# Head outputs turned in free columns of score banks, and retention's weights laid out in long runs

### What is the reference?

```python
# layer 0: retention, then a gated ConvFFN; layer 1: differential attention, then a ConvFFN
# x (8, 2048, 1024); every branch is x = x + rms_norm(h, g)
def retention(xn, w_in, w_out):
    proj = xn @ w_in                      # 1024 x 6144: 4 heads of q 256, k 256, v 512, g 512
    q, k, v, g = split(proj)
    ...                                   # rotary; per chunk of 128: masked inner + decayed state
    return (silu(g) * rms_norm(out)) @ w_out

def diff_attention(xn, k_sh, v_sh, w_q, ...):      # 8 heads, two maps of 64 each
    p = softmax(causal(q @ k))            # for both maps
    a = p[:, :, 0] - lam * p[:, :, 1]
    o = rms_norm(a @ v, subln_g) * (1.0 - lambda_init)
    return o.reshape(B, S, H * 2 * d) @ w_out
```

### What was edited?

Three things. (1) A head output of ranges 0 to 2 is turned as part of a later step's scores: the second block on the diagonal uses only columns 128 to 511 of its two banks, and the four transposes go into the first 128 columns of both. The host step is the first such step at least 8 steps after the head's last one: three heads later, so 21 of the 32 outputs have one. ScalarE empties those columns into `oT` right after that step's exponential, and the scores two steps later wait for it too. The last three outputs of range 2 are turned in bank 7 from the ninth step of range 3 on; range 3 stays as it was. (2) Retention's weights are laid out on the host by head, so that every partition reads one run: 2048 numbers for queries, 2048 for keys, 4096 each for values and gates; the buffers are split accordingly. (3) Head 0's loads of values and gates wait until the first range of x has landed. One semaphore now counts both first tables.

```diff
-    a_w_in = din("a_w_in", [1024, 6144])
+    a_w_in = din("a_w_in", [H_RET, 128, 12288])
...
+        def load(w, h, o, n, e):
+            pool.dma_start(out=w.rearrange("p a b -> p (a b)"), in_=a_w_in[h][:, o:o + n]).then_inc(*e.inc(h))
+
         def load_wq(h):
-            pool.dma_start(out=wqk[:, :, 0:256], in_=a_w_in[:, h * 256:(h + 1) * 256].rearrange("(c p) n -> p c n", p=128)).then_inc(*e_wq.inc(h))
+            load(wq, h, 0, 2048, e_wq)
...
         def load_wvg(h):
...
+            load(wv[h % 2], h, 4096, 4096, e_wv[h % 2])
+            load(wg[h % 2], h, 8192, 4096, e_wg[h % 2])
...
         load_wq(0)
         load_wk(0)
+
+        pool.wait_ge(e_xs[0].sem, e_xs[0][0])
         load_wvg(0)
...
-    TURN = {i + (5, 7, 7, 9)[UNITS[n][0]]: n for i, n in END.items()}
+    HOST = {}
+    for i, n in END.items():
+        host = [k for k, (r, h, kb) in enumerate(STEPS) if kb == 4 * r + 1 and r < 3 and k >= i + 8 and k not in HOST]
+        if host:
+            HOST[host[0]] = n
+
+    TURN = {}
+    for i, n in END.items():
+        if n not in HOST.values():
+            TURN[max([i + 9, FIRST[3] + 9] + [k + 2 for k in TURN])] = n
...
@@ scores(i), TensorE
                 pe.wait_ge(t_p.sem, t_p[i - 2])
+                if i - 2 in HOST:
+                    pe.wait_ge(t_oTa.sem, t_oTa[HOST[i - 2]])
...
+            if i in HOST:
+                u = HOST[i]
+                pe.wait_ge(t_on.sem, t_on[u])
+                for q in range(4):
+                    mm = pe.transpose(PS(i % 2 * 2 + q // 2).bitcast(BF16)[:, q % 2 * 128:(q % 2 + 1) * 128], onb[u % 3][:, q, :], ident_bf)
             mm.then_inc(*t_st.inc(i))
...
@@ ScalarE
+        def turned(i):
+
+            r, h = UNITS[HOST[i]]
+            act.wait_ge(b_lam.sem, b_lam["gsub"])
+            act.mul(out=oT[r][:, h, :].rearrange("p (a b) -> p a b", a=2),
+                    in_=psum[:, i % 2 * 1024:i % 2 * 1024 + 1024].bitcast(BF16).rearrange("p (a b) -> p a b", a=2)[:, :, 0:256], mul=gsub).then_inc(*t_oTa.inc(HOST[i]))
...
             if i + 2 < NSTEP:
                 weights(i + 2)
+                if i + 2 in HOST:
+                    turned(i + 2)
```

More of the change, by code:

```diff
@@ L123, in build @@
     xn = [buf(f"xn{r}", O + r * 8 * KB, [8, 512], BF16) for r in range(NR)]
-    wqk = buf("wqk", O + 32 * KB, [8, 512], BF16)
-    wvg = [buf(f"wvg{i}", O + 40 * KB + i * 16 * KB, [8, 1024], BF16) for i in range(2)]
+    wq = buf("wq", O + 32 * KB, [8, 256], BF16)
+    wk = buf("wk", O + 36 * KB, [8, 256], BF16)
+    wv = [buf(f"wv{i}", O + 40 * KB + i * 16 * KB, [8, 512], BF16) for i in range(2)]
+    wg = [buf(f"wg{i}", O + 48 * KB + i * 16 * KB, [8, 512], BF16) for i in range(2)]
     QKB = [O + 72 * KB + i * 8 * KB for i in range(2)]
@@ L161, in build @@
     e_wo = [dma_ev(f"wout{i}_in", ["in"]) for i in range(2)]
-    e_cs = [dma_ev(f"cossin{i}_in", ["in"]) for i in range(2)]
-    e_rtab = dma_ev("rtab_in", ["in"])
+    e_cs = [dma_ev("tables_in", ["cossin", "rtab"]), dma_ev("cossin1_in", ["in"])]
     e_wq = dma_ev("wq_in", range(4))
@@ L227, in A_sp @@
         sp.dma_start(out=xs[0], in_=xT_v[:, :, 0:512]).then_inc(*e_xs[0].inc(0))
-        sp.dma_start(out=cossin[:, :, 0:512], in_=cs_v[:, :, 0:512]).then_inc(*e_cs[0].inc("in"))
-        sp.dma_start(out=rtab, in_=rtab_d.rearrange("p (a b) -> p a b", a=4)[:, :, 0:256]).then_inc(*e_rtab.inc("in"))
+        sp.dma_start(out=cossin[:, :, 0:512], in_=cs_v[:, :, 0:512]).then_inc(*e_cs[0].inc("cossin"))
+        sp.dma_start(out=rtab, in_=rtab_d.rearrange("p (a b) -> p a b", a=4)[:, :, 0:256]).then_inc(*e_cs[0].inc("rtab"))
         sp.wait_ge(e_wg[0].sem, e_wg[0][0])
@@ L240, in A_pool @@
         pool.dma_start(out=cmat, in_=cmat_d.rearrange("p (a b) -> p a b", a=4)).then_inc(*e_cmat.inc("in"))
+        def load(w, h, o, n, e):
+            pool.dma_start(out=w.rearrange("p a b -> p (a b)"), in_=a_w_in[h][:, o:o + n]).then_inc(*e.inc(h))
         def load_wq(h):
-            pool.dma_start(out=wqk[:, :, 0:256], in_=a_w_in[:, h * 256:(h + 1) * 256].rearrange("(c p) n -> p c n", p=128)).then_inc(*e_wq.inc(h))
+            load(wq, h, 0, 2048, e_wq)
         def load_wk(h):
-            pool.dma_start(out=wqk[:, :, 256:512], in_=a_w_in[:, 1024 + h * 256:1024 + (h + 1) * 256].rearrange("(c p) n -> p c n", p=128)).then_inc(*e_wk.inc(h))
+            load(wk, h, 2048, 2048, e_wk)
         def load_wvg(h):
-            w = wvg[h % 2]
-            pool.dma_start(out=w[:, :, 0:512], in_=a_w_in[:, 2048 + h * 512:2048 + (h + 1) * 512].rearrange("(c p) n -> p c n", p=128)).then_inc(*e_wv[h % 2].inc(h))
-            pool.dma_start(out=w[:, :, 512:1024], in_=a_w_in[:, 4096 + h * 512:4096 + (h + 1) * 512].rearrange("(c p) n -> p c n", p=128)).then_inc(*e_wg[h % 2].inc(h))
+            load(wv[h % 2], h, 4096, 4096, e_wv[h % 2])
+            load(wg[h % 2], h, 8192, 4096, e_wg[h % 2])
         def load_wout(i):
@@ L331, in qk @@
                     pe.wait_ge(a_xn.sem, a_xn[r, kc])
-                m = pe.matmul(PS(qk_bank(u, dc)), lhsT=wqk[:, kc, dc * 128:(dc + 1) * 128], rhs=xn[r][:, kc, :], start=(kc == 0), stop=(kc == 7))
+                m = pe.matmul(PS(qk_bank(u, dc)), lhsT=(wq, wk)[dc // 2][:, kc, dc % 2 * 128:(dc % 2 + 1) * 128], rhs=xn[r][:, kc, :], start=(kc == 0), stop=(kc == 7))
             m.then_inc(*a_qk.inc((u, dc)))
@@ L343, in vg @@
             for kc in range(8):
-                m = pe.matmul(PS(0), lhsT=xn[r][:, kc, tk], rhs=w[:, kc, 0:512], start=(kc == 0), stop=(kc == 7))
+                m = pe.matmul(PS(0), lhsT=xn[r][:, kc, tk], rhs=wv[h % 2][:, kc, :], start=(kc == 0), stop=(kc == 7))
             m.then_inc(*a_v.inc(i))
@@ L350, in vg @@
             for kc in range(8):
-                m = pe.matmul(PS(1), lhsT=xn[r][:, kc, tk], rhs=w[:, kc, 512:1024], start=(kc == 0), stop=(kc == 7))
+                m = pe.matmul(PS(1), lhsT=xn[r][:, kc, tk], rhs=wg[h % 2][:, kc, :], start=(kc == 0), stop=(kc == 7))
             m.then_inc(*a_g.inc(i))
@@ L630, in A_dve @@
             normed(0, c)
-        dve.wait_ge(e_cs[0].sem, e_cs[0]["in"])
-        dve.wait_ge(e_rtab.sem, e_rtab["in"])
+        dve.wait_ge(e_cs[0].sem, e_cs[0].total)
         rotate(0, 0)
@@ L1453, in build @@
     t_on = ev("t_on", NU)
-    t_tr = ev("t_tr", NU)
-    t_oT = ev("t_oT", NU)
+    t_tr = ev("t_tr", [u for u in NU if u not in HOST.values()])
+    t_oT = ev("t_oT", [u for u in NU if u not in HOST.values()])
+    t_oTa = ev("t_oTa", HOST.values())
     def evicted(eng, k):
@@ L1470, in turn_bank, with was_turned @@
         return 7 if u + 1 < len(UNITS) else 6
+    def was_turned(eng, u):
+        host = [i for i, n in HOST.items() if n == u]
+        if host:
+            eng.wait_ge(t_st.sem, t_st[host[0]])
+        else:
+            eng.wait_ge(t_tr.sem, t_tr[u])
     def per_query(v):
@@ L1830, in normed @@
             if u >= 3:
-                dve.wait_ge(t_tr.sem, t_tr[u - 3])
+                was_turned(dve, u - 3)
             dve.tensor_tensor(out=onb[u % 3], in0=of32, in1=per_query(rsb), op=ALU.mult).then_inc(*t_on.inc(u))
@@ L1863, in At_end @@
         eng.wait_ge(t_oT.sem, t_oT.total)
+        eng.wait_ge(t_oTa.sem, t_oTa.total)
     C = Post("c", hbb, sqc, rstd_c, 4, 8)
@@ L1883, in C_pe @@
         pe.wait_ge(t_oT.sem, t_oT[last - 1])
+        pe.wait_ge(t_oTa.sem, t_oTa.total)
         for r in RNG:
@@ L1993, in _const_tables, with _lay_in @@
     return cm.reshape(128, 512), cs.reshape(128, 2 * T), rt.reshape(128, 4 * 640), kdec
+def _lay_in(w):
+    out = []
+    for h in range(4):
+        parts = [w[:, o + h * n:o + (h + 1) * n] for o, n in ((0, 256), (1024, 256), (2048, 512), (4096, 512))]
+        out.append(np.concatenate([p.reshape(8, 128, -1).transpose(1, 0, 2).reshape(128, -1) for p in parts], axis=1))
+    return np.ascontiguousarray(np.stack(out))
 def _lay_up(w):
@@ L2031, in make_in_maps @@
     shared = {
-        "a_w_in": np.ascontiguousarray(g("a_w_in")[0]), "a_w_out": np.ascontiguousarray(g("a_w_out")[0]),
+        "a_w_in": _lay_in(g("a_w_in")[0]), "a_w_out": np.ascontiguousarray(g("a_w_out")[0]),
         "w_kv": np.ascontiguousarray(g("w_kv")), "b_w_q": np.ascontiguousarray(g("b_w_q")[0]),
```

### What does the profiler show before the change?

The page is one execution under the profiler, slowest core; times in us unless marked ns, Lnnn a source line. Parts: engine busy times, 40 slices in busy tenths (PEclk is TensorE's granted clock), DMA queues, the critical chain, the costliest instruction groups (busy, mean ns, idle before and its releaser), DMA issues.

```text
span 2169.6 us, 35441 instructions; the slowest of 8 cores (2149.2 to 2169.6 us)
## 1 busy us (share of the span) xinstructions
PE 2018.6 (93%) x11293; PEld 962.2 (44%) x11484; DVE 1289.3 (59%) x1991; ACT 1125.6 (52%) x1642; POOL 577.7 (27%) x510
## 2 busy tenths in 40 slices
PE   4889999999999999999998888999998999999995
PEld 1334444444444444444443444555643444444442
DVE  3566666661549763798364665534346876469823
ACT  2655555555445543444444455668966554444431
POOL 2211111110315330453140211112123443035313
PEclk8999999999999999999999999999998999999998
DMA  8403130222124453354491000002051344534542
GB/s 178 132 11 49 14 46 11 49 40 69 64 63 76 81 96 70 81 116 84 80 154 42 1 1 1 2 2 40 2 167 28 59 78 74 92 88 92 107 94 78
DMA packets 70259, 141.76 MB, mean 65 GB/s; under 512 B 3136, under 2 KB 30528, under 8 KB 70080
## 3 DMA queue, kind: packets, MB, share of 16 engines
q0 software_dynamic: 47696, 94.51, 26.3%
q1 hardware_dynamic: 22384, 44.96, 6.1%
HBM read 217.19 MB, written 16.78 MB: 108 GB/s over the span
## 4 chain that ended last, share of the span: by engine, by line
PE 79%; DVE 6%; DMA 5%; issue 5%; ACT 2%; POOL 2%; DVEq 0%; POOLq 0%; another core or an unknown queue 0%; ACTq 0%; SPq 0%
PE psum L1076 23%; PE psum L1085 13%; PE psum L713 7%; PE psum L1627 5%; PE psum L344 4%; PE psum L351 4%; PE psum L332 4%; PE psum L1597 3%; PE psum L1567 2%; PE psum L1561 2%; PE psum L1553 2%; DMA wvg<-a_w_in 2%; DMA wd<-w_down 2%; DMA wu<-w_up 1%; PE psum L387 1%
## 5 line engine op out<-in xcount | busy, mean ns | idle before, releaser
L1076 PE MATMUL psum<-xnh,wu 128*128 128x512 bf16 x2760 | 606.1, 379 | 6.5 <-DMA wu<-w_up 3.6
L1076 PEld LDWEIGHTS psum<-xnh,wu 128*128 128x128 bf16 x2816 | 275.3, 98 | 336.3 <-issue 5.3
L1719 ACT ACTIVATE pT<-psum 128x1024 bf16<-128x1024 f32 (+1 forms) x288 | 266.0, 985 | 62.5 <-PE psum L1597 39.0
L1284 DVE SCALAR_TENSOR_TENSOR acc<-psum,small,acc 128x1023 f32<-128x1023 f32 x176 | 225.5, 1281 | 79.2 <-ACT acc L1179 70.0
L1085 PE MATMUL psum<-mT,wd 128*128 128x512 bf16 x1164 | 262.4, 383 | 10.2 <-DMA wd<-w_down 9.0
L1179 ACT ACTIVATE acc<-psum,small 128x1022 f32<-128x1022 f32 (+1 forms) x176 | 211.3, 1203 | 109.3 <-PE psum L1076 86.7
L1024 POOL TENSOR_TENSOR mT<-sgf,acc 128x1024 bf16<-128x1024 bf16 x88 | 194.4, 2209 | 273.8 <-DVE acc L1287 273.8
L1287 DVE SCALAR_TENSOR_TENSOR acc<-psum,small,acc 128x1022 f32<-128x1022 f32 x176 | 225.5, 1281 | 19.1 <-DVE acc L1284 0.9
L1085 PEld LDWEIGHTS psum<-mT,wd 128*128 128x128 bf16 x1188 | 116.9, 99 | 152.9 <-issue 16.8
L1627 PE MATMUL psum<-vaug,pT 128*128 128x129 bf16 x2112 | 172.2, 222 | 2.0 <-DVE accs L1797 1.5
L610 DVE SCALAR_TENSOR_TENSOR Sf<-Sf,psum 128x512 f32<-128x512 f32 x112 | 76.7, 687 | 120.2 <-PE psum L397 115.9
(11 more groups left out here) (163 smaller groups left out, 2672.0 us busy)
## 6 DMA issues: line engine op xcount, KB each, us to landing
wu<-w_up POOLq DMA_DIRECT2D x88, 512.0 KB, 5.8
wd<-w_down POOLq DMA_DIRECT2D x27, 704.0 KB, 7.8
xs<-xT SPq DMA_DIRECT2D x8, 2048.0 KB, 10.2
wvg<-a_w_in POOLq DMA_DIRECT2D x8, 1024.0 KB, 14.1
x_spill<-x SPq DMA_DIRECT2D x4, 2048.0 KB, 13.5
x<-x_spill SPq DMA_DIRECT2D x4, 2048.0 KB, 22.8
wqk<-a_w_in POOLq DMA_DIRECT2D x8, 512.0 KB, 6.3
wout<-a_w_out POOLq DMA_DIRECT2D x2, 2048.0 KB, 15.8
```

Source lines behind the costliest of these rows:

```text
L1076: m = pe.matmul(PS(bb + rr), lhsT=self.wu[ws][:, kc, j * 128:(j + 1) * 128], rhs=self.xnh[:, kc, rr * 512:(rr + 1) * 512], start=(kc == 0) ...
L1284: dve.scalar_tensor_tensor(out=acc[:, 1:1024], in0=h[:, 0:1023], scalar=self.cw(1, fcj), in1=acc[:, 1:1024], op0=ALU.mult, op1=ALU.add).th ...
L1719: act.activation(out=pT[i % 3][:, :, c0:512], in_=psum[:, i % 2 * 1024:i % 2 * 1024 + 1024].rearrange("p (a b) -> p a b", a=2)[:, :, c0:51 ...
```

### How fast was the old version?

| | |
|---|---|
| median of 3 runs | 2171.29 us |
| profiled execution, its time | 2171.13 us |
| its span, slowest core (all cores: 2149.2 to 2169.6) | 2169.6 us |
| TensorE busy | 2018.6 us (93%) |
| VectorE busy | 1289.3 us (59%) |
| ScalarE busy | 1125.6 us (52%) |
| GpSimd busy | 577.7 us (27%) |
| chain that ended last: TensorE / VectorE / DMA / issue / ScalarE | 79% / 6% / 5% / 5% / 2% |
| attention's scores (first to last start) | 1155.7 to 1592.2 us |

### What happened to the run time?

Change in run time: -0.91%.

The kernel takes 2151.51 us after the change (median of 4 runs, 2148.09 to 2153.94), against 2171.23 us before, measured beside it: a ratio of 0.9909 (95% interval 0.9888 to 0.9929), 19.7 us less. Executions in which the clock of one die fell and the time grew by some per cent are left out of every median here; of the runs after the change that is one, 2232.09 us, of the kernel that turns late in bank 7.

The account below looks back on a forecast made before the run. The prediction took DMA to bound the start and TensorE attention's first three ranges. From 2171.3 us it subtracted 6 for the start and 16 for attention, giving 2149 us, range 2139 to 2162.

Parts of the forecast that it names:

- TensorE's waits around the turn would fall away: Attention's first three ranges: nearly all 20.4 us go, 15.9 of projections waiting for VectorE and 4.5 of turns for input.
- only 16 of the 20.4 us of waits would be gained, with 4 us given back: Attention: 4 us lost to new waits in the dense stretch and for three turns moved into the last range, leaving 16.
- the nearest row: Attention: profile row used to put each new ScalarE eviction at 0.586 us, 12.3 us for 21 turns.
- the start would give 6 us: Start: gates' weights land at 33 to 38 us, the second x moves equally; 4 to 8 us come off, 6 taken.
- the way to a slower kernel: ScalarE's 12.3 us delay score banks and long packets crowd x by some 10 us: about 2173 us; slower given 0.04.

### Why was the prediction right in the total and off in both terms?

The time was forecast as 2149 us (2139 to 2162), faster; it is 2151.5 us. The main cause of the 19.7 us is attention: a turned head output no longer takes the bank through which the next range's projections go. With attention's part of the change alone and the old loads of retention, the kernel takes 2151.83 us, within 0.4 us of the time with everything; first to last scores fall from 436.9 to 415.3 us there (medians of the cores).

- **That TensorE's waits around the turn would fall away: right.** Before the change projections waited 15.9 us for VectorE to empty the turned output, and the turns 4.5 us for their input; after it neither wait is in the trace. Two thirds of attention's gain belong to the shared bank: with the outputs turned in the same late steps, but in the bank of the projections, attention took 430.1 us, 15.0 us more than after the change, and the kernel 2166.95 us. One third, 436.9 - 430.1 = 6.8 us, belongs to turning later, when the normalised output has long been there. On a core with the same clock in all three kernels (0.99) the two parts are 13.4 and 7.9 us.
- **That only 16 of the 20.4 us of waits would be gained, with 4 us given back: this term was too small.** ScalarE's eviction of a turned output took 682 ns, not the 586 ns of the nearest row, 14.3 us in all; but TensorE waited only 2.0 us for it, in seven places. Attention gave 21.8 us. Two things put it above the named waits. A sixth wait for the normalised output, 2.5 us, lay behind the window that was read, so 22.9 us of waits went, not 20.4. And on that core with the same clock the idle time fell by 17.3 us, but the busy time for the same matmuls fell too, by 4.0 us (404.9 to 400.9); part of that is stalls recorded as busy, by an estimate 0.16 us for each wait behind a turn, and the rest is open.
- **That the start would give 6 us: this is the term that failed.** It took the earlier issue of the second x as a gain on the chain, with TensorE idle for that load. The issue did come earlier, 37.62 instead of 41.67 us on the slowest cores (35.2 to 37.6 us instead of 38.0 to 42.1 on all). But TensorE had idled only 0.9 to 5.2 us for the second x, by core, and by the median under 2: less than the 6 us were there to be saved. A median of some 3 us more was saved in waits for weights (7.8 us on the slowest core). And it was paid for in front, which the sum had put at nothing: with long runs of queries' and keys' weights the first statistics start at 20.5 us instead of 16.3, and GpSimd, which must issue two loads before its squares, lets TensorE wait 1.8 us more (before at most 0.4). Retention's output projection starts 1.7 us earlier by the median of the cores, 5.0 us on the slowest, and the total does not show even that. The danger itself, long packets crowding out x, stood in the prediction as the way to a slower kernel; it came true in part, with no share in the sum.
- **That x is crowded by the weights' runs: shown.** With long runs and nothing held back, the first statistics start at 29.1 us and the kernel takes 2159.39 us; with short runs and the new order they start at 16.7 us. The Trainium skill, in "DMA: Bandwidth & Descriptors", section "Queues, rings and completion order", says that each DMA engine goes round its queues by whole packets and drains one packet before it turns to the next queue. The trace agrees: with values and gates behind x both times, queries' weights landed 12.2 us after their issue in long runs and 20.3 us in short ones, while x, in the other queue, took 18.91 us instead of 13.59, and 29.78 with long runs and nothing held back. The weights' 3.28 MB came in 720 packets of the profile instead of 4304, 4.6 KB each instead of 0.76, against some 2.1 KB a packet for x's queue in all of them. Whether a packet of the profile is the one that the skill means, no run shows.
- **What the sum left out.** Attention and start together give 21.8 + 1.7 = 23.5 us by the medians, the measured time 19.7. The untouched feed-forward stretch between them took 647.0 us instead of 642.8. On the slowest cores TensorE waited there 9.8 us for up and down weights instead of 7.6 (6.8 + 3.0 against 5.9 + 1.7), so that is part of it. The cores enter the stretch within 4.3 us of each other instead of 8.8, which could make them ask for the same weights closer together. The runs do not bear that out step by step: in the four other kernels the cores entered within 3.9 to 10.2 us of each other and the stretch took 644.6 to 645.9 us, 644.6 at the widest and more than before the change in each. No run tests it, and the rest of the 4.2 us stays open too.

So the total came out near by luck: two errors, 5.8 us too little for attention and 4.3 us too much for the start, nearly cancelled, and the untouched stretches took a little back.

### What carries over to other kernels?

Where a small side product shares the single PSUM bank of a stream of projections, count its whole trip (write, other engine's read, release), and look for free columns in a bank whose release is awaited later anyway, even if the engine that evicts is slower at it (here 682 ns on ScalarE against 484 on VectorE). Layout and order of loads are one decision: here long runs took their share from the x that was loaded beside them, and paid only when they were held back behind what was needed first. A gain at a load is worth only what the first engine that needs it was really waiting for, after every earlier delay is put in; read that wait on every core, since here it was 0.9 us on one and 5.2 us on another. And a wait that is summed over a window should be looked for on both sides of it.

### What did the runs show of the hardware?

The granted clock of TensorE in attention's output projection comes out differently in executions that do nearly the same work. From the last scores to the last start of that projection most cores take about 82.5 or about 87.4 us, with a few between. Before the change 2 of 8 cores took the longer time, after it 6 of 8; with attention's part alone 7 of 8, and in the two kernels with other loads 8 and 6 of 8. With the outputs turned late but in the projections' bank none took 87 (80.8 to 86.4 us). Three stretches of 10 us from the same place, core 1 (83.7 us) and then core 3 (87.2 us) after the change; the number behind GpSimd's is the clock:

```profile
1598.00:1608.00 10.00, 6.50 (x31) 2.82 (x29) 4.01 (x4) 7.46 (x14) 3.25 (x2) 1.00 0.00 0
1608.00:1618.00 10.00, 9.87 (x46) 4.40 (x46) 9.90 (x10) 7.57 (x14) 6.54 (x4) 1.00 0.01 2
1618.00:1628.00 10.00, 7.55 (x35) 3.16 (x33) 6.49 (x9) 7.58 (x14) 2.04 (x2) 1.00 0.00 0
```

```profile
1611.00:1621.00 10.00, 6.49 (x31) 2.85 (x29) 4.02 (x4) 7.45 (x14) 3.25 (x2) 0.92 0.00 1
1621.00:1631.00 10.00, 10.00 (x36) 3.93 (x36) 9.90 (x10) 4.94 (x9) 6.53 (x4) 0.74 0.01 2
1631.00:1641.00 10.00, 9.87 (x46) 4.24 (x44) 3.86 (x7) 9.06 (x17) 0.00 (x0) 1.00 0.01 2
```

After the same 6.5 us of work in 10, one core goes on at full clock, while the other's, 0.92 over that stretch, falls to a mean of 0.74, a mix of the two levels of 2.4 and 1.2 GHz; 36 matmuls then fill the time of 46. The slowest core of the profiled executions was at the longer time before (87.7 us) and after (87.2 us), so the difference between these two does not hang on it. Why faster attention goes with the longer time in more cores was not settled.
